# Eight-core encoder block: token positions spread by a matmul, rotation angles computed while x arrives, x tiles 0 and 1 loaded singly, low products per k tile, K's halves swapped first

## The chip, the cores and the metric

The kernel runs on the 8 cores of one Trainium2 chip, with one program and no exchange between cores. A time is the device time in microseconds (us) of the slowest core; the time of a kernel is the median of several runs. Engines: TensorE (PE; PEld is its weight load), VectorE (DVE), ScalarE (ACT), GpSimd (POOL), SyncE (SP, which here only issues weight loads).

## The reference

One block over 2048 tokens with 1024 features, cut to what matters here:

```python
u = rms_norm(h, g_pre_mix)
z_glu, q, k, v, z_gate = split(u @ w_in)
a, b = split(z_glu)
c = causal_depthwise_conv(a * sigmoid(b), conv_dw_w, conv_dw_b)      # 31 taps, 512 channels
y_conv = silu(layer_norm(c)) @ w_conv_out
ang = positions[..., None] * 10000 ** (-arange(32) / 32)
q, k = rope(q, cos(ang), sin(ang)), rope(k, cos(ang), sin(ang))      # t1*cos - t2*sin, t2*cos + t1*sin
y_attn = sliding_window_sink_attention(q, k, v) @ w_attn_out
...                                                                  # gates, w_out, ConvGLU mixer, embedding gate
```

## The kernel before

Each core owns 256 tokens and takes 128 tokens ahead of them, so its window is 384 tokens wide. Activations lie with features on partitions, so `x_win` has 8 tiles of 128 features by 384 tokens. Weights come as a stream of blocks of 128x1024 (eight 128x128 tiles, 512 KB), issued by SP into a ring of 8 slots; block n is loaded when block n-8 has been used. To keep float32 accuracy each operand is split in a rounded part and a rest: ACT rounds a weight block (`w_hi`), POOL subtracts (`w_lo`), ACT and DVE do the same with x (`u_hi`, `u_lo`), and each product is three matmuls, hi by hi, hi by lo and lo by hi ("low products" are those with `w_lo`).

The order on each engine is written out by hand; an engine runs its list in order and stops at each semaphore that is not there yet. The stretch that matters is the first 60 us:

- **GLU.** Blocks 0 to 3 hold the first four output tiles of the GLU projection by k tile (`by_tile` with `in_halves`), so TensorE can start when the first x tiles are there. ACT's list alternates between `x_tiles(k)` (two `u_hi`), `round_half` (half a weight block each) and squares of x (`x_squares`). Blocks 4 to 7 hold the other four tiles.
- **Norm of x.** DVE adds the squares (`x_sum`, `x_total`), one matmul with ones sums them over partitions (`x_sums`), ACT takes the root (`root`, which writes `r_row` and its square), DVE refines it (`norm_root`, three steps) into `r_x`. `glu_scale(j)` multiplies GLU tile pair j by `r_x`, ACT's `glu_gate(j)` takes the sigmoid, `glu(j)` multiplies.
- **Angles.** `angle_start` (four DVE operations) and `angle_rest` (five) reduce position times frequency; ACT's `sines` writes `sin_t` and `cos_t`; `trig_scale` multiplies both by `r_x`.
- **Rotation.** QKV blocks 8 to 13 are K, four pairs of query heads, V, with `full_block`. `rope_swap(j)` (ACT) writes the swapped halves, `rope(j)` (DVE) combines. TensorE starts query pair 3 (QKV block 4) only after `rope_done` 1 (K rotated), and V after `rope_done` 3, because they reuse the PSUM banks.
- **Conv taps.** The 31-tap convolution is 30 DVE operations per tile, put between other work by `taps(n)`; the first tap is ACT's `first_tap`.

The two waits of TensorE on the rotation are these lines:

```python
            for j in range(PAIRS + 2):
                if j < PAIRS:
                    pe.wait_ge(glu_done, (2, 2, 4, 4)[j])
                else:
                    pe.wait_ge(rope_done, (1, 3)[j - PAIRS])
```

After QKV come the gate projections (`gate_a_block`, `gate_b_block`) with the attention between them, the output projections, the mixer and the embedding gate.

Of the kernel before, what the change touches and what calls it, by code (L numbers as in the profile page):

```python
# [104 lines left out]
for _name, _n in (("g_pre_mix", KD_), ("conv_w", NC * TAPS), ("conv_b", NC), ("ln_g", NC), ("ln_b", NC),  # L105
                  ("g_post_mix", KD_), ("g_pre_ffn", KD_), ("ffn_w", NF * FTAPS), ("ffn_b", NF), ("g_post_ffn", KD_),
                  ("sinks", 2 * PAIRS), ("halo_sinks", 2), ("inv_freq", 1), ("sin_sign", 1), ("half_pi", 1),
                  ("eps", 1), ("before_mask", 1), ("before_kept", 1)):
    _col(_name, _n)
NCOL = sum(w for _, w in COLS.values())  # L110

# [12 lines left out]
def build_kernel(nc, x, p, positions, weights, columns, identity, out):  # L124
    with ExitStack() as ctx:
# [72 lines left out]
        pos_i = before_ffn("pos_i", [P, W], I32)  # L198
# [34 lines left out]
        X_RUN = 6, 7  # L233
        GLU_BANK = (1, 3), (0, 2), (4, 5), (1, 3)
# [60 lines left out]

        turns = bank(X_RUN[0], W)

# [23 lines left out]
        x_loaded = [sem(f"x_loaded_{k}") for k in range(KD_ // 2)]  # L321
        half_loaded = [sem(f"half_loaded_{n}") for n in range(IN_HALVES)]
# [45 lines left out]
        def _(sp):  # L368
# [16 lines left out]
            sp.dma_start(col[:, KD_:], columns[:, KD_:]).then_inc(const_loaded, 16)  # L385
            sp.dma_start(pos_i[:, :], positions[0:1, :].broadcast_to([P, W])).then_inc(pos_loaded, 16)
            for n in range(4, SLOTS):
                load_block(n)
# [7 lines left out]
        def _(pool):  # L396
# [4 lines left out]
            def rest_of_block(n):  # L401
                slot = n % SLOTS
                if n < 4:
# [24 lines left out]
        def _(act):  # L428
# [35 lines left out]

            def warm_root():
# [37 lines left out]
            def first_tap(j):  # L503

                act.wait_ge(glu_done, j + 1)
                copy(conv_acc[:, j], conv_in[:, j, 0:T], ACT.Identity, bias=column("conv_b", j),
# [183 lines left out]
            warm_root()  # L690
            act.wait_ge(gains_loaded, 16)
            round_half(0, 0)
            x_tiles(0)
# [8 lines left out]
            x_squares(3)  # L702
            round_blocks(B_GLU + 6)
            act.wait_ge(const_loaded, 16)
            root(X, X_SUM, D, W)
            for j in range(NC):
                glu_gate(j)
                if j == NC - 1:
                    sines()
                if j == 1:  # L710
                    first_tap(0)
                    first_tap(1)
                round_blocks(B_GLU + 2 * j + SLOTS)
# [109 lines left out]
        def _(pe):  # L823
# [14 lines left out]
            def by_tile(n0, banks, hi, lo, cols, hi_there, lo_there, depth=8, rests_last=False,  # L838
# [10 lines left out]

                def rests(i):  # L850
                    pe.wait_ge(*split(n0 + i))
                    for k in range(i * per_block, (i + 1) * per_block):
                        for o in range(n):
                            last = products(i, w_lo, o, k, hi, stop=(k == depth - 1))
                    last.then_inc(block_done, 1)

                for i in range(blocks):
# [13 lines left out]
                    if not rests_last:  # L871
# [218 lines left out]
            warm_up(4)  # L1090
            by_tile(B_GLU, GLU_BANK[0] + GLU_BANK[1], u_hi, u_lo, [GLU_COLS] * 4, u_hi_ready, u_lo_ready, in_halves=True)
            x_sums()
            for j in range(2, NC):
                if j == 3:
# [68 lines left out]
        def _(dve):  # L1163
# [58 lines left out]

            def angle_start():
                dve.wait_ge(const_loaded, 16)
                dve.wait_ge(pos_loaded, 16)
                trig_link(V.tensor_copy(turns, pos_i[:, :]))
                trig_link(V.tensor_scalar(angle[:, :], turns, column("inv_freq"), None, ALU.mult))
# [3 lines left out]
            def angle_rest():  # L1231
# [3 lines left out]
                trig_link(V.scalar_tensor_tensor(r, turns, -C2, r, ALU.mult, ALU.add))  # L1235
# [555 lines left out]
```

## Time and profile before

| | |
|---|---|
| median of 3 runs (lowest to highest) | 396.61 us (396.53 to 396.8) |
| the profiled execution's own time | 395.82 us |
| its span, slowest core (core 7) | 394.0 us |
| spans of the 8 cores | 391.2 to 394.0 us |
| PE busy | 380.1 us, 96% of the span, 3051 matmul records |
| POOL, ACT, DVE busy | 321.0, 240.6, 234.5 us |
| read from HBM | 66.20 MB, 171 GB/s over the span |

A float32 matmul of this kernel has two records. The span runs from the first to the last instruction of a core; the time has 1.8 us more around it. PEclk is the clock that was granted to TensorE, 1.00 for 2.4 GHz and 0.50 for 1.2 GHz; a stretch before the first entry of that record reads 1.00 whatever it was. Times of rows are us from the span's start on core 7.

### The profile page before, as it was taken

The numbers are of one execution on the slowest core, as the hardware profiler recorded it, in microseconds if no ns is written. First come the engines' busy times: TensorE is split into PE (matmuls) and PEld (weight loads), VectorE is DVE, ScalarE is ACT, GpSimd is POOL, SyncE is SP. The second block draws the span as 40 slices with busy tenths as digits, with TensorE's granted clock in tenths as the row PEclk, the third lists the DMA queues.
The fourth block names the chain that finished last, engine by engine and source line by source line (L and its number), as shares of the span: only waits on it lengthen the run. The fifth ranks groups of instructions, "written<-read, shape, count | busy, mean of one in ns | idle before, by whom it ended". The sixth has DMA issues, their size and how long they took to land.

```text
span 394.0 us, 7849 instructions; the slowest of 8 cores (391.2 to 394.0 us)
## 1 busy us (share of the span) xinstructions
PE 380.1 (96%) x3051; PEld 371.5 (94%) x3051; DVE 234.5 (60%) x533; ACT 240.6 (61%) x441; POOL 321.0 (81%) x300
## 2 busy tenths in 40 slices
PE   6999979999999999997999999999999999999996
PEld 3989969999999999997999999999999999999996
DVE  1399998998988643499456777755553002111942
ACT  3677596799597844781645655666666234447741
POOL 1777897579999796996369999999999798699950
PEclk9899999999999999999899999999999999999999
DMA  7997543445356656546366565655555565566111
GB/s 188 320 305 215 162 160 109 158 150 157 127 160 167 209 167 204 166 136 185 107 167 205 171 201 171 192 182 177 198 166 206 168 201 175 198 174 199 69 42 67
DMA packets 20340, 67.75 MB, mean 172 GB/s; under 512 B 2384, under 2 KB 3792, under 8 KB 20304
## 3 DMA queue, kind: packets, MB, share of 16 engines
q1 hardware_dynamic: 18432, 64.63, 52.5%
q10 hardware_dynamic: 1872, 2.63, 2.3%
q8 instruction: 24, 0.39, 0.5%
q14 instruction: 12, 0.10, 0.1%
HBM read 66.20 MB, written 1.05 MB: 171 GB/s over the span
## 4 chain that ended last, share of the span: by engine, by line
PE 79%; DVE 11%; DMA 4%; ACT 3%; issue 2%; SPq 0%; DVEq 0%; ACTq 0%
PE ps L831 16%; PE ps L835 16%; PE ps L832 16%; PE ps L847 14%; DMA w_stage<-in_weights 4%; PE ps L1082 3%; PE ps L1083 3%; PE ps L1081 3%; DVE ps L1261 2%; DVE ps L1182 2%; PE ps L1032 1%; PE ps L1011 1%; PE ps L1027 1%; PE ps L1005 1%; PE ps L1004 1%
## 5 line engine op out<-in xcount | busy, mean ns | idle before, releaser
L412 POOL TENSOR_TENSOR w_lo<-w_stage,w_hi 128x512 fp32r<-128x512 f32 (+1 forms) x294 | 319.0, 1126 | 58.2 <-ACT w_hi L437 46.9
L437 ACT ACTIVATE w_hi<-w_stage 128x1024 fp32r<-128x1024 f32 x114 | 115.9, 1051 | 34.5 <-PE ps L847 18.4
L831 PE MATMUL ps<-y_hi,w_hi 128*128 128x258 f32 (+1 forms) x384 | 94.4, 283 | 0.0
L832 PE MATMUL ps<-y_lo,w_hi 128*128 128x258 f32 (+1 forms) x384 | 94.3, 283 | 0.0
L831 PEld LDWEIGHTS ps<-y_hi,w_hi 128*128 128x128 f32 x384 | 73.1, 190 | 0.1
L832 PEld LDWEIGHTS ps<-y_lo,w_hi 128*128 128x128 f32 x384 | 72.7, 189 | 0.1
L835 PE MATMUL ps<-y_hi,w_lo 128*128 128x258 f32 (+1 forms) x384 | 54.2, 284 | 0.0
L835 PEld LDWEIGHTS ps<-y_hi,w_lo 128*128 128x128 f32 x384 | 49.9, 191 | 0.0
L831 PE MATMUL ps<-u_hi,w_hi 128*128 128x258 f32 (+1 forms) x176 | 45.6, 293 | 2.9 <-DVE q_block L1308 1.6
L1261 DVE SCALAR_TENSOR_TENSOR ps<-conv_in,col,ps 128x258 f32<-128x258 f32 x112 | 46.6, 483 | 0.1
L832 PE MATMUL ps<-u_lo,w_hi 128*128 128x258 f32 (+1 forms) x176 | 44.4, 286 | 0.0
L831 PEld LDWEIGHTS ps<-u_hi,w_hi 128*128 128x128 f32 x176 | 33.1, 188 | 4.6 <-DVE q_block L1308 1.8
L832 PEld LDWEIGHTS ps<-u_lo,w_hi 128*128 128x128 f32 x176 | 33.1, 188 | 0.0
L1434 DVE COPY acc<-ps 128x256 f32<-128x256 f32 x7 | 2.9, 420 | 43.9 <-PE ps L847 28.4
L1474 DVE SCALAR_TENSOR_TENSOR g_conv<-ps,col,g_conv 128x256 f32<-128x256 f32 x22 | 10.7, 484 | 26.5 <-ACT g_conv L653 26.5
L835 PE MATMUL ps<-u_hi,w_lo 128*128 128x258 f32 (+1 forms) x176 | 25.4, 286 | 0.0
L1082 PE MATMUL ps<-f_lo,w_hi 128*128 128x256 f32 x88 | 24.8, 281 | 0.0
L1083 PE MATMUL ps<-f_hi,w_lo 128*128 128x256 f32 x88 | 24.7, 281 | 0.0
L1081 PE MATMUL ps<-f_hi,w_hi 128*128 128x256 f32 x88 | 24.6, 280 | 0.0
L835 PEld LDWEIGHTS ps<-u_hi,w_lo 128*128 128x128 f32 x176 | 23.2, 188 | 0.0
L656 ACT ACTIVATE g_act<-g_conv 128x256 f32<-128x256 f32 x22 | 9.2, 419 | 22.5 <-DVE g_conv L1477 22.5
L653 ACT ACTIVATE g_conv<-ps,col 128x256 f32<-128x256 f32 x22 | 12.2, 557 | 7.4 <-DVE ps L1472 7.4
(224 smaller groups left out, 718.8 us busy)
## 6 DMA issues: line engine op xcount, KB each, us to landing
w_stage<-in_weights SPq DMA_DIRECT2D x120, 512.0 KB, 3.7
x_win<-in_x ACTq DMA_DIRECT2D x4, 384.0 KB, 10.4
w_stage<-in_weights SPq DMA_DIRECT2D x4, 256.0 KB, 7.6
out_h<-x_win ACTq DMA_DIRECT2D x8, 128.0 KB, 1.9
p_feat<-in_p SPq DMA_DIRECT2D x1, 256.0 KB, 16.3
pos_i<-in_positions SPq DMA_DIRECT2D x1, 192.0 KB, 14.2
col<-in_columns SPq DMA_DIRECT2D x1, 132.0 KB, 14.5
ident<-in_identity SPq DMA_DIRECT2D x1, 64.0 KB, 16.8
```

The source lines that it names most:

```text
L412: last = nc.gpsimd.tensor_tensor(w_lo[:, slot, part], w_stage[:, slot, part], w_hi[:, slot, part].bitcast(F32), ALU.subtract)
L437: copy(w_hi[:, n % SLOTS], w_stage[:, n % SLOTS], ACT.Copy).then_inc(hi_ready["act"], 1)
L653: copy(g_conv[:, t % 2], ps[:, up_bank(t)[0], REACH:T], ACT.Identity, bias=column("ffn_b", t), scale=column("ffn_w", FTAPS * t + 2)).then_ ...
L831: nc.tensor.matmul(to, w_hi[:, slot, k], hi[:, k, cols], start=(k == 0), stop=False)
L832: nc.tensor.matmul(to, w_hi[:, slot, k], lo[:, k, cols], start=False, stop=False)
L835: last = nc.tensor.matmul(to, w_lo[:, slot, k], hi[:, k, cols], start=False, stop=(k == 7))
L847: return nc.tensor.matmul(bank(banks[o], width), w[:, (n0 + i) % SLOTS, k % per_block * n + o], x[:, k, cols[o]], start=start, stop=stop)
L1081: nc.tensor.matmul(to, w_hi[:, slot, at % 8], f_hi[:, k], start=(k == 0), stop=False)
L1082: nc.tensor.matmul(to, w_hi[:, slot, at % 8], f_lo[:, k], start=False, stop=False)
L1083: last = nc.tensor.matmul(to, w_lo[:, slot, at % 8], f_hi[:, k], start=False, stop=(k == NF - 1))
L1261: V.scalar_tensor_tensor(dst, src, column("conv_w", t + j * TAPS), old, ALU.mult, ALU.add).then_inc(conv_tap, 1)
L1474: V.scalar_tensor_tensor(g_conv[:, n], gate[:, 1:1 + OWN], column("ffn_w", FTAPS * t + 1), g_conv[:, n], ALU.mult, ALU.add).then_inc(tap1_ ...
```

## The change

The parts of it, in the order of the program:

- The column array is put in another order, so that ACT's small first load holds the frequencies and constants too (12 columns in place of 8); the rest of it (260 columns) is loaded by SP after weight block 4, before it was 264 columns after block 3.
- Positions were loaded by SP as a broadcast to 128 partitions (192 KB). Now ACT loads one row of 384, DVE converts it to float (`positions_float`), and a matmul with a row of ones spreads it over the partitions in PSUM (`spread_positions`), between the second and third of the four warm-up matmuls.
- x tiles 0 and 1 are loaded by a DMA each, where they were one DMA together; ACT starts on tile 0 when it is there.
- The angle operations on DVE go between the first `u_rest`, ahead of the sums of squares. ACT loads the sine table at the start, takes the sines behind the squares of x, and only then loads the table of the root.
- In the first half of GLU the low products of a k tile follow its other products directly; POOL signals after half a block (`lo_half`).
- First taps of conv tiles 0 and 1 go to PSUM. In ACT's list no weight blocks are rounded between the last `glu_gate` and K's `rope_swap`. The taps between DVE's other work are dealt out differently (37 by the end of the rotation, 34 before).

```diff
+            ANGLE_BANK = 4, 5
-            for n in range(4, SLOTS):
+            load_block(4)
+            sp.dma_start(col[:, EARLY:], columns[:, EARLY:]).then_inc(const_loaded, 16)
+            for n in range(5, SLOTS):
...
+                        last.then_inc(lo_half, 1)
...
-            act.dma_start(col[:, 0:KD_], columns[:, 0:KD_]).then_inc(gains_loaded, 16)
-            for k in range(KD_ // 2):
+            act.dma_start(col[:, 0:EARLY], columns[:, 0:EARLY]).then_inc(gains_loaded, 16)
+            act.dma_start(pos_i[:, :], positions[0:1, :]).then_inc(pos_loaded, 16)
+            act.dma_start(x_win[:, 0], x[:, 0]).then_inc(x0_loaded, 16)
+            act.dma_start(x_win[:, 1], x[:, 1]).then_inc(x_loaded[0], 16)
+            for k in range(1, KD_ // 2):
                 load_x(k)
...
             x_squares(3)
+            sines()
+            round_blocks(B_GLU + 5)
+            warm_root()
+            root(X, X_SUM, D, W)
             round_blocks(B_GLU + 6)
-            act.wait_ge(const_loaded, 16)
-            root(X, X_SUM, D, W)
             for j in range(NC):
                 glu_gate(j)
-                if j == NC - 1:
-                    sines()
...
-                round_blocks(B_GLU + 2 * j + SLOTS)
+                if j < NC - 1:
+                    round_blocks(B_GLU + 2 * j + SLOTS)
...
+                        if in_halves:
+                            if k % 2:
+                                pe.wait_ge(*split(n0 + i))
+                            else:
+                                pe.wait_ge(lo_half, i + 1)
+                            rests_of(i, k)
...
+            def spread_positions():
+                pe.wait_ge(pos_float, 1)
+                nc.tensor.matmul(pos_rows, ones[0:1, :], pos_f[:, :], start=True, stop=True).then_inc(pos_spread, 1)
...
+            def positions_float():
+                dve.wait_ge(pos_loaded, 16)
+                V.tensor_copy(pos_f[:, :], pos_i[:, :]).then_inc(pos_float, 1)
...
-            dve.wait_ge(gains_loaded, 16)
-            for f in range(KD_):
+            positions_float()
+            angle_start()
+            u_rest(0)
+            angle_reduced()
+            u_rest(1)
+            angle_rest()
+            for f in range(2, KD_):
                 u_rest(f)
...
             x_total()
-            angle_start()
             norm_root(X, X_SUM, D, W, r_x[:, :])
             glu_scale(0)
             glu(0)
-            angle_rest()
             glu_scale(1)
             glu(1)
```

On ACT, from the last squares of x (`x_sq`) to the first sigmoid (`glu_sg`), there stood before:

```order
L495 ACTIVATE x_sq<-x_win 128x768 x3
L437 ACTIVATE w_hi<-w_stage 128x1024 x2
L460 ACTIVATE r_row<-ps,col 128x384
L463 ACTIVATE r_sq<-r_row 128x384
L501 ACT_TABLE_LOAD
L501 ACTIVATE glu_sg<-ps 128x288
```

and now stands:

```order
L505 ACTIVATE x_sq<-x_win 128x768 x3
L522 ACTIVATE sin_t<-trig,col 128x384
L524 ACTIVATE cos_t<-trig,col 128x384
L444 ACTIVATE w_hi<-w_stage 128x1024
L476 ACT_TABLE_LOAD
L476 ACTIVATE warmed<-ones 128x1
L467 ACTIVATE r_row<-ps,col 128x384
L470 ACTIVATE r_sq<-r_row 128x384
L444 ACTIVATE w_hi<-w_stage 128x1024
L511 ACT_TABLE_LOAD
L511 ACTIVATE glu_sg<-ps 128x288
```

The sines, a table load and the one-element operation that forces it have come in front of the root; one of two weight roundings has gone behind it.

On ACT, from the last sigmoid of GLU to the first two swaps (`ps<-ps`, 384 wide for K), there stood before:

```order
L501 ACTIVATE glu_sg<-ps 128x288
L511 ACT_TABLE_LOAD
L511 ACTIVATE sin_t<-trig,col 128x384
L513 ACTIVATE cos_t<-trig,col 128x384
L437 ACTIVATE w_hi<-w_stage 128x1024 x2
L523 ACTIVATE ps<-ps 32x384 x4
L523 ACTIVATE ps<-ps 32x258 x4
```

and now stands:

```order
L511 ACTIVATE glu_sg<-ps 128x288
L534 ACTIVATE ps<-ps 32x384 x4
L444 ACTIVATE w_hi<-w_stage 128x1024 x2
L534 ACTIVATE ps<-ps 32x258 x4
```

K's swap follows the last sigmoid directly, and the two roundings stand behind it.

On DVE, from the last operation of the sums of squares (`ssum<-ssum,ps`) to the second GLU pair, there stood before:

```order
L1226 CAST ps<-pos_i 128x384
L1227 TENSOR_SCALAR angle<-ps,col 128x384
L1228 TENSOR_SCALAR ps<-angle 128x384
L1229 TENSOR_SCALAR ps<-ps 128x384
L1191 TENSOR_SCALAR ps<-ps 128x384
L1194 TENSOR_TENSOR ps<-ps,r_sq 128x384
L1196 SCALAR_TENSOR_TENSOR r_x<-ps,r_row 128x384
L1278 TENSOR_TENSOR ps<-ps,r_x 128x288 x2
L1283 TENSOR_TENSOR conv_in<-ps,glu_sg 128x288
L1234 SCALAR_TENSOR_TENSOR trig<-ps,angle 128x384
L1235 SCALAR_TENSOR_TENSOR trig<-ps,trig 128x384
```

and now stands:

```order
L1251 TENSOR_TENSOR ssum<-ssum,ps 128x384
L1228 TENSOR_SCALAR ps<-ps 128x384
L1231 TENSOR_TENSOR ps<-ps,r_sq 128x384
L1233 SCALAR_TENSOR_TENSOR r_x<-ps,r_row 128x384
L1320 TENSOR_TENSOR ps<-ps,r_x 128x288 x2
L1325 TENSOR_TENSOR conv_in<-ps,glu_sg 128x288
L1320 TENSOR_TENSOR ps<-ps,r_x 128x288 x2
L1325 TENSOR_TENSOR conv_in<-ps,glu_sg 128x288
```

The nine angle operations are gone from here; they now stand at the head of DVE's list, around `u_lo` of x tiles 0 and 1.

## Rows read from the trace of the kernel before

**Rows 1.** The list of cores: span, and mean granted clock of TensorE.

```profile
core 3: 391.2 us, clock 1.000
...
core 7: 394.0 us, clock 0.991
```

**Rows 2.** Timeline of PE, core 7: start, duration, engine, line, operation, [idle before, releaser].

```profile
1.46 5.21 PE L888 MATMUL ps<-warm,ones 128*128 128x384 f32 x8 [1.46 <-DVE warm L1520]
9.13 0.85 PE L847 MATMUL ps<-u_hi,w_hi 128*128 128x288 f32 x4 [2.46 <-ACT u_hi L475]
...
14.01 0.69 PE L847 MATMUL ps<-u_hi,w_hi 128*128 128x288 f32 x4
...
25.20 0.91 PE L897 MATMUL ps<-ssum,ones 128*128 128x384 f32 x2 [0.90 <-DVE ssum L1214]
...
52.91 0.39 PE L831 MATMUL ps<-u_hi,w_hi 128*128 128x258 f32 x1 [1.27 <-DVE kT L1305]
...
57.68 0.44 PE L831 MATMUL ps<-u_hi,w_hi 128*128 128x384 f32 x1 [1.64 <-DVE q_block L1308]
```

**Rows 3.** Stretches of core 7: from:to, length, then busy us of each engine, PEclk, DMA share, GB/s.

```profile
9.84:13.05 3.21, 3.21 (x14) 3.21 (x14) 1.89 (x3) 1.81 (x4) 2.44 (x4) 0.50 0.91 248
25.20:51.64 26.44, 26.44 (x194) 25.97 (x194) 24.65 (x52) 17.31 (x26) 22.06 (x18) 1.00 0.67 203
57.68:180.00 122.32, 122.24 (x1004) 118.71 (x1005) 93.10 (x235) 91.02 (x202) 105.91 (x111) 1.00 0.52 161
180.00:190.00 10.00, 7.81 (x53) 7.42 (x52) 7.43 (x9) 0.90 (x2) 3.71 (x3) 0.86 0.50 142
```

**Rows 4.** Timeline of ACT, core 7.

```profile
14.33 1.12 ACT L475 ACTIVATE u_hi<-x_win,col 128x384 fp32r<-128x384 f32 x2 [0.64 <-DMA x_win<-in_x]
16.46 1.15 ACT L487 ACTIVATE w_hi<-w_stage 128x512 fp32r<-128x512 f32 x2 [1.01 <-DMA w_stage<-in_weights]
...
18.35 1.11 ACT L475 ACTIVATE u_hi<-x_win,col 128x384 fp32r<-128x384 f32 x2
...
20.40 2.31 ACT L495 ACTIVATE x_sq<-x_win 128x768 f32<-128x768 f32 x3
...
26.21 0.58 ACT L460 ACTIVATE r_row<-ps,col 128x384 f32<-128x384 f32 x1 [1.61 <-PE ps L897]
...
44.50 0.41 ACT L501 ACTIVATE glu_sg<-ps 128x288 f32<-128x288 f32 x1 [4.54 <-DVE ps L1278]
44.93 1.28 ACT L511 ACT_TABLE_LOAD   x1
46.22 0.62 ACT L511 ACTIVATE sin_t<-trig,col 128x384 f32<-128x384 f32 x1
...
49.27 3.33 ACT L523 ACTIVATE ps<-ps 32x384 f32<-32x384 f32 x8
```

**Rows 5.** Timeline of DVE, core 7.

```profile
18.98 2.77 DVE L1201 SCALAR_TENSOR_TENSOR u_lo<-x_win,col,u_hi 128x384 fp32r<-128x384 f32 x2 [2.84 <-ACT u_hi L475]
...
25.06 0.56 DVE L1226 CAST ps<-pos_i 128x384 f32<-128x384 int32 x1
...
30.79 0.56 DVE L1234 SCALAR_TENSOR_TENSOR trig<-ps,angle 128x384 f32<-128x384 f32 x1
...
40.06 4.03 DVE L1261 SCALAR_TENSOR_TENSOR ps<-conv_in,col,ps 128x258 f32<-128x258 f32 x10
```

**Rows 6.** DMA queues, 4 to 11 us: SP's queue is q1, ACT's is q10.

```profile
q10 hardware_dynamic: 348, 0.97, 57.5%
q1 hardware_dynamic: 339, 0.63, 42.1%
```

**Rows 7.** DMA issues, 0 to 60 us: tile, engine, count, size, median us to landing.

```profile
pos_i<-in_positions SPq DMA_DIRECT2D x1, 192.0 KB, 14.2
...
col<-in_columns ACTq DMA_DIRECT2D x1, 4.0 KB, 3.1
```

**Rows 8.** Timeline of POOL, core 7: the rests of weight blocks 4 and 5.

```profile
23.73 5.01 POOL L412 TENSOR_TENSOR w_lo<-w_stage,w_hi 128x512 fp32r<-128x512 f32 x4 [0.82 <-ACT w_hi L437]
```

More of the change, by code:

```diff
@@ L294, in small @@
             return ps[:, CONV_BANK + 1, small_at[0] - n:small_at[0]]
-        turns = bank(X_RUN[0], W)
+        pos_rows, turns = bank(ANGLE_BANK[0], W), bank(ANGLE_BANK[1], W)
         s_max, s_m = small(2 * PAIRS), small(2 * PAIRS)
@@ L402, in rest_of_block @@
                 slot = n % SLOTS
+                last = None
                 if n < 4:
@@ L463, in root, with warm_sine @@
                 copy(r_sq[:, 0:n], r_row[:, 0:n], ACT.Square).then_inc(row_square, 1)
+            def warm_sine():
+                copy(warmed[:, :], ones[:, 0:1], ACT.Sin)
             def warm_root():
@@ L505, in first_tap @@
                 act.wait_ge(glu_done, j + 1)
-                copy(conv_acc[:, j], conv_in[:, j, 0:T], ACT.Identity, bias=column("conv_b", j),
+                to = bank(CONV_BANK + j) if j < 2 else conv_acc[:, j]
+                copy(to, conv_in[:, j, 0:T], ACT.Identity, bias=column("conv_b", j),
                      scale=column("conv_w", j * TAPS)).then_inc(conv_begun, 1)
@@ L848, in products, with rests_of @@
                                             x[:, k, cols[o]], start=start, stop=stop)
+                def rests_of(i, k):
+                    for o in range(n):
+                        last = products(i, w_lo, o, k, hi, stop=(k == depth - 1))
+                    if k == (i + 1) * per_block - 1:
+                        last.then_inc(block_done, 1)
                 def rests(i):
@@ L852, in rests @@
                     for k in range(i * per_block, (i + 1) * per_block):
-                        for o in range(n):
-                            last = products(i, w_lo, o, k, hi, stop=(k == depth - 1))
-                    last.then_inc(block_done, 1)
+                        rests_of(i, k)
                 for i in range(blocks):
@@ L870, in by_tile @@
                             products(i, w_hi, o, k, lo)
-                    if not rests_last:
+                        if in_halves:
[3 more added lines that the diff above has]
+                                pe.wait_ge(lo_half, i + 1)
+                            rests_of(i, k)
+                    if not (rests_last or in_halves):
                         rests(i)
@@ L1089, in _ @@
             pe.wait_ge(setup, SETUPS)
-            warm_up(4)
+            warm_up(2)
+            spread_positions()
+            warm_up(2)
             by_tile(B_GLU, GLU_BANK[0] + GLU_BANK[1], u_hi, u_lo, [GLU_COLS] * 4, u_hi_ready, u_lo_ready, in_halves=True)
@@ L1093, in _ @@
             for j in range(2, NC):
-                if j == 3:
+                if j == 2:
+                    pe.wait_ge(trig_ready, 2)
+                else:
                     pe.wait_ge(glu_done, 1)
@@ L1221, in trig_link, with angle_reduced @@
                 dve.wait_ge(trig_step, trig_steps[0])
+            def positions_float():
+                dve.wait_ge(pos_loaded, 16)
+                V.tensor_copy(pos_f[:, :], pos_i[:, :]).then_inc(pos_float, 1)
             def angle_start():
[L1224 to L1227, printed above, removed]
+                dve.wait_ge(gains_loaded, 16)
+                dve.wait_ge(pos_spread, 1)
+                trig_link(V.tensor_scalar(angle[:, :], pos_rows, column("inv_freq"), None, ALU.mult))
                 trig_link(V.tensor_scalar(turns, angle[:, :], float(1 / TWO_PI), MAGIC, ALU.mult, ALU.add))
                 trig_link(V.tensor_scalar(turns, turns, -MAGIC, None, ALU.add))
-            def angle_rest():
+            def angle_reduced():
                 r = trig[:, 0]
@@ L1530, in _ @@
             glu(0)
-            angle_rest()
             glu_scale(1)
             glu(1)
-            taps(1)
-            glu_scale(2)
-            taps(4)
-            glu(2)
-            taps(10)
-            glu_scale(3)
+            dve.wait_ge(const_loaded, 16)
+            taps(2)
+            glu_scale(2)
+            taps(2)
+            glu(2)
+            taps(12)
+            glu_scale(3)
+            taps(1)
             glu(3)
-            taps(6)
             trig_scale()
-            taps(4)
+            taps(8)
             for j in range(PAIRS + 1):
                 rope(j)
-                taps(3 if j < PAIRS - 1 else 0)
+                taps(3 if j < PAIRS else 0)
             value_out()
```

26 lines of the change are left out of this document (17 added, 9 removed).

## Prediction

> **What bounds the kernel now.** I read the list of cores first, then the timeline of TensorE, and then what its waits wait for. Core 7 is the slowest at 394.0 us [rows 1] and stands for all in the sum. Its TensorE waits at five places that matter. Four lie before 58 us: 2.46 us until the first `u_hi`, 0.90 before the matmul that sums the squares (`x_sums`, at 25.20), 1.27 for K rotated, 1.64 for the third rotation [rows 2]. The fifth lies at 180 to 190 us and is not touched. Between `x_sums` and the wait for K TensorE is busy 26.44 of 26.44 us, and from V's start at 57.68 to 180 us 122.24 of 122.32 [rows 3]. So from `x_sums` on every microsecond counts, and what V's start gains, the end gains: each later block is loaded and rounded against TensorE's own progress.
>
> Ahead of `x_sums` it is otherwise. The matmul follows DVE's last addition, this follows the last squares (20.40 to 22.71), these follow the last `u_hi` (18.35 to 19.46), and ACT's list comes down to there from two landings, x tiles 4 and 5 at 14.33 and weight block 2 at 16.46 [rows 4]. TensorE has 0.90 us over [rows 2]. There the bound is DMA and ACT.
>
> **What goes.** The nine angle operations leave DVE's list behind `x_sums`: four began at 25.06, five at 30.79, 0.6 us apart [rows 5]. DVE is the bound of the rotations: in 25.20 to 51.64 it is busy 24.65 us [rows 3]. Of the first four only what lay behind the root's arrival counts: `r_row` starts at 26.21 and takes 0.58 [rows 4], so the refinement could have begun at 26.8 and began behind the four at 27.5, which is 0.7. The other five count in full, 3.0. Before K is rotated there stand 25 taps of 0.4 us [rows 5] before and after (1+4+10+6+4 against 2+2+12+1+8), and nine more up to the third rotation in both; that cancels. So counted from the start of `r_row` K is rotated 3.7 us earlier: 52.9 - 26.2 - 3.7 = 23.0 us behind it, and the third rotation, before at 57.6, 27.7 us behind it [rows 2].
>
> ACT's part of it goes too: from the last sigmoid's end at 44.91 to K's swap at 49.27 lie 4.36 us of table load, sines and two roundings [rows 4]. The swap now waits only for K's product, and the roundings behind it have blocks in hand, since nothing in TensorE waits for weights in this stretch.
>
> **What is added ahead of the root.** Between squares and root ACT now has the two sines (0.62 each), one rounding (at most the 1.15 that a block took in two halves), a table load (1.28) and a one-element operation [rows 4]: 3.5 us behind the squares where they overlap a little. That is where `r_row` began before (22.71 to 26.21), waiting for the sum matmul. It fits, with nothing to spare; so `r_row` starts 3.5 behind the squares in either case.
>
> The load before the sines starts 0.02 us behind the sigmoid's end (44.50 + 0.41), and the sine 0.01 behind the load's [rows 4]; by these rows a switch of tables costs the load alone. The Trainium skill ("ScalarE: Activation LUTs", What ACT_TABLE_LOAD costs) adds a drain of about 1.38 us to each switch; an estimate by it puts this kernel at 395.5, for the reason given with the rivals.
>
> **x tiles 0 and 1 single.** From 4 to 11 us ACT's queue moved 348 packets and SP's 339, though x packets hold more bytes [rows 6]: the queues take turns by packet. Pairs of x tiles (3 KB packets) so travel packet for packet with half blocks (2 KB, as many packets): x 0, 1 with the second half of block 0, x 2, 3 and x 4, 5 with the halves of block 1, x 6, 7 with block 2. Single tiles have as many packets each as a pair had, so each x piece now travels one weight piece later: x 0 and x 1 in the place of two pairs, x 4, 5 with block 2, x 6, 7 with block 3. So x tile 0 comes sooner, but tiles 4, 5 land about when block 2 landed, 16.4 in place of 14.33. ACT then has its two `u_hi` (about 1.0) to do before it rounds block 2, which it began at 16.46 [rows 4]. All behind it is 0.95 later: last `u_hi` to 20.4, squares to 23.65. Tiles 6, 7 must be there at 19.3; block 3, with which they travel, was there by then: its rounding fitted between 19.46 and 20.40.
>
> `x_sums` follows 0.95 later if DVE keeps its distance. The other end: DVE took 2.77 us for the last two `u_lo`, where another operation of that kind and width takes 0.56 [rows 5]; undisturbed, it would only have three additions of 0.56 behind the squares, and the matmul would come at 25.35, 0.15 later. The rigid shift is nearest to the rows; I take 0.8, `x_sums` at 26.0. `r_row` then starts at about 27.1.
>
> **The two waits.** K is rotated at 27.1 + 23.0 = 50.1; TensorE asks for it at 26.0 + 26.44 = 52.4. The third rotation is there at 54.8; QKV block 4 takes 3.1 us (52.91 to 56.04), so V asks at 55.6. Both waits go, with 2.3 and 0.8 us to spare. Late next is weight block 5. It is rounded behind root and square (27.1 + 0.58 + 0.58 + 1.0 = 29.3) and POOL takes two halves of 1.25 [rows 8], to 31.8. TensorE, whose next blocks are 3.2 us long (GLU, 12.8 us in four), asks for block 5 some 3.9 us behind `x_sums`, at 29.9, as block 4's products stand between, and for its low products 16 products on, at about 32.1. If `x_sums` comes early while ACT stays late, this waits 0.3 us at most; I take 0.1.
>
> **What costs nothing.** The single position row, the conversion of one partition and the matmul with one row are in no trace. The conversion is bounded by that of 128 partitions, 0.56 [rows 5], and by nothing. The row's landing is near the columns' 3.1 us on the same queue [rows 7], so at 4.3; then conversion, spreading matmul and two warm-ups of 1.3 us each (5.21 for four [rows 2]; the spreading is as wide) bring TensorE's first product to about 8.8, bounds 7 to 9.7, against 9.13. This start is covered: TensorE does six k tiles in 14.01 to 24.30, 1.7 each [rows 2], has four pieces to wait for anyway, and ends at about 24.8, ahead of `x_sums`. Uncovered it would cost what exceeds 26.0. The same cover takes the low products per k tile (same count; each may wait for POOL) and the seven issues on ACT in place of five, which end before x lands. Loading 192 KB less on SP brings blocks 4 to 7 earlier, for which ACT does not wait on this core. First taps in PSUM: the same operations.
>
> **The sum.** -1.27 - 1.64 + 0.8 + 0.1 = -2.0 us. The profiled execution's own 395.82 becomes 393.8; the median of the runs shown is 0.8 above that execution, so **394.6 us**. Own range of this case: 394.0 (sums 0.15 later) to 395.4 (sums 0.95 later, third rotation missing its margin by some tenths).
>
> **Rivals.**
> - *The sums do not come later.* If x keeps its landings, by SP's queue running dry of earlier pieces, the full 2.9 is gained, and up to 0.4 us of TensorE's 0.90 wait with it: 393.3 to 393.7. Against it speak the equal packet counts.
> - *Tables drain.* The switch to the root's table is made with squares, sines and a rounding just behind it in ACT, and could cost its 1.28 twice over: `r_row` at 28.4, block 5 rounded at 30.6 for 29.9, POOL's halves at 33.1 for 32.1, so some 0.9 more wait, 395.5; both other waits stay gone or within 0.5. Against it speaks the row at 44.93, with no gap on either side [rows 4]. The page on ScalarE named above is where such a drain stands.
> - *TensorE's clock falls.* Before, 2.46 us without work were followed by half clock from 9.84 to 13.05 [rows 2, 3], and the 2.2 us in 180 to 190 by a mean of 0.86 on this core, while core 3 shows 1.000 throughout [rows 1]; the 0.90 us at 24.3 were followed by none. After the change TensorE has k tiles 0 and 1 done by about 12.6 and waits some 1.7 us for the two next `u_hi` and ACT's half of block 1 behind them, and some 1.2 us before `x_sums`. A fall before 20 us is covered; one behind `x_sums` costs half of 3.2 us: 394.6 + 1.6 = 396.2, no measurable change.
> - *Positions hold two queues* (the other side). The conversion is now first in DVE's list, ahead of every `u_lo`, and the spreading matmul stands ahead of every product in TensorE's. Before, positions took 14.2 us to land [rows 7], in a place where nobody waited. First product = landing + 4.5 (0.56 and three times 1.3). Eight k tiles of 1.7 must end by 26.0, so a first product at 12.4 and a landing at 7.9 are free; from 9.9 on the 2.0 us are used up, from 10.7 on it is slower by more than can be told from none; at 12 it is 394.6 + 4.1 = 398.7. For it speaks that one row now stands ahead of all; against, the 3.1 us of the columns.
>
> **How the numbers follow.** Forecast 0.55, sums not later 0.13, tables drain 0.05, clock 0.17, positions 0.10. A measurement of this kernel tells about 0.2%, 0.8 us, from no change: under 395.8 is faster, over 397.4 slower. Forecast, early sums and drain are faster (0.73), the clock's case is within (0.17), positions slower (0.10). The range reaches from the early sums to just over the clock's case, 393.3 to 396.4; what is left out is mainly the positions.
>
> **What would show it.** In TensorE's timeline the waits before QKV block 4 and V are gone and V starts near 55.6; `x_sums` stands near 26.0, with a wait in front of it that is no smaller than before. ACT's `u_hi` of tiles 4 and 5 waits for DMA until about 16.4. A table load stands between the sines and `r_row` with no gap, and `r_row` starts near 27.1. PEclk stays at 1.00 from 14 us to the wait at 180. Wrong it is if `x_sums` comes past 27, if a product of GLU waits for `w_hi` or `w_lo` of block 5 by more than 0.3 us, or if V still waits for DVE.

## The result, and the profile after

The changed kernel is slower: ratio 1.0147 to the kernel before (95% interval 1.0096 to 1.0199). Its runs scatter, 397.83 to 403.8 us, where those of before lie within 395.6 to 396.8; the median of all is 403.63 for 396.57 (the run at 411.57, in which two neighbouring cores show a mean clock of 0.93, is left out of the ratio, as are such runs below). I had forecast 394.6. The profiled execution took 403.46.

The list of cores of the changed kernel: span, and mean granted clock.

```profile
core 0: 396.2 us, clock 0.991
...
core 6: 401.7 us, clock 0.981
core 7: 393.3 us, clock 1.000
```

One core makes the time. Core 7, the slowest before [rows 1], gained 0.7 us; core 6 was at 393.0 and lost 8.7. Of the other runs core 6 has 402.0 us in the one at 403.8, and 391.2 in the one at 397.83, so the loss is not there in every run. TensorE of core 6, and then of core 7, at the places of [rows 2]:

```profile
59.93 0.58 PE L850 MATMUL ps<-u_hi,w_hi 128*128 128x258 f32 x1 [7.87 <-DVE kT L1347]
...
65.26 0.45 PE L850 MATMUL ps<-u_hi,w_hi 128*128 128x384 f32 x1
```

```profile
8.80 0.76 PE L866 MATMUL ps<-u_hi,w_hi 128*128 128x288 f32 x4 [1.12 <-ACT u_hi L485]
...
26.45 0.88 PE L930 MATMUL ps<-ssum,ones 128*128 128x384 f32 x2
56.67 0.44 PE L850 MATMUL ps<-u_hi,w_hi 128*128 128x384 f32 x1 [0.89 <-DVE q_block L1350]
```

On core 6 the wait for K, which was to vanish, is 7.87 us; after this idle time TensorE works at half clock (granted 0.52 in 55.6 to 65.8), so that QKV block 4 takes 5.3 us for 3.1. V starts at 65.26; before it was 56.55 on this core, and these 8.7 us are the loss of the span. On core 7 V starts 1.0 us sooner than before, not 2.0. VectorE of core 6 at the scaling of the angles:

```profile
43.57 11.04 DVE L1332 TENSOR_TENSOR cos_t<-cos_t,r_x 128x384 f32<-128x384 f32 x1
54.53 0.55 DVE L1333 TENSOR_TENSOR sin_t<-sin_t,r_x 128x384 f32<-128x384 f32 x1
```

A multiplication of 0.55 us takes 11.04, with nothing in front of it and no semaphore named. GpSimd of core 6 over the same time, and ScalarE's first wait in it:

```profile
29.00 25.20 POOL L419 TENSOR_TENSOR w_lo<-w_stage,w_hi 128x512 fp32r<-128x512 f32 x20 [0.98 <-ACT w_hi L444]
62.46 2.52 POOL L419 TENSOR_TENSOR w_lo<-w_stage,w_hi 128x512 fp32r<-128x512 f32 x2 [8.27 <-ACT w_hi L444]
```

```profile
59.97 1.45 ACT L534 ACTIVATE ps<-ps 32x258 f32<-32x258 f32 x4 [10.22 <-DVE kT L1347]
```

Twenty rests run back to back until 54.20, and `cos_t` ends 0.4 us behind the last. GpSimd stops there because ScalarE, itself waiting for K, rounds no more blocks. On the other cores the same operation is late by less; core 7 with its GpSimd, and core 0:

```profile
44.43 1.05 DVE L1332 TENSOR_TENSOR cos_t<-cos_t,r_x 128x384 f32<-128x384 f32 x1
45.41 1.65 DVE L1333 TENSOR_TENSOR sin_t<-sin_t,r_x 128x384 f32<-128x384 f32 x1
```

```profile
29.86 33.32 POOL L419 TENSOR_TENSOR w_lo<-w_stage,w_hi 128x512 fp32r<-128x512 f32 x26 [0.96 <-ACT w_hi L444]
```

```profile
45.02 3.59 DVE L1332 TENSOR_TENSOR cos_t<-cos_t,r_x 128x384 f32<-128x384 f32 x1
48.53 1.65 DVE L1333 TENSOR_TENSOR sin_t<-sin_t,r_x 128x384 f32<-128x384 f32 x1
```

In the kernel before, VectorE of core 7 at the second tap of a conv tile and at the same scaling, and GpSimd around it:

```profile
35.28 1.28 DVE L1261 SCALAR_TENSOR_TENSOR ps<-conv_in,col,conv_acc 128x258 f32<-128x258 f32 x1
...
47.87 0.55 DVE L1290 TENSOR_TENSOR cos_t<-cos_t,r_x 128x384 f32<-128x384 f32 x1
48.34 0.55 DVE L1291 TENSOR_TENSOR sin_t<-sin_t,r_x 128x384 f32<-128x384 f32 x1
```

```profile
36.90 10.21 POOL L412 TENSOR_TENSOR w_lo<-w_stage,w_hi 128x512 fp32r<-128x512 f32 x8 [0.63 <-ACT w_hi L437]
48.38 10.35 POOL L412 TENSOR_TENSOR w_lo<-w_stage,w_hi 128x512 fp32r<-128x512 f32 x8 [1.26 <-ACT w_hi L437]
```

The scaling fell into GpSimd's only pause between 36.9 and 58.7, which is 47.1 to 48.4. GpSimd ran dry there because ScalarE came late with the next block: it had waited 4.54 us for VectorE ahead of the last sigmoid, and then it loaded the sine table and took the sines [rows 4]. In the changed kernel ScalarE rounds that block 19.7 us behind `x_sums` on core 7, before 22.1, and GpSimd's rests run through (29.86 to 63.18).

That leads to **theory 1**: a VectorE operation that reads two tensors from SBUF (`cos_t` and `r_x`; in the row at 35.28 `conv_in` and `conv_acc`), asked for while GpSimd is at work, has to wait for a boundary between GpSimd's operations and can lose it to the next one. The Trainium skill ("SBUF — State Buffer", SBUF: two separate sides) says that such a VectorE operation and a GpSimd operation share a port pair as an exclusive lock, which whichever starts first keeps for its whole instruction. The rows agree that one blocks the other (0.55 against 1.05 to 11.04 us); waiting past eight boundaries is more than one instruction. **Theory 2**: VectorE was held up at that point of its program for a reason of its own, whatever the operands.

The second loss is in front of `x_sums`, which comes at 26.82 on the mean of the eight cores, where it was 24.55 (2.3 later; 1.25 on core 7). The first product comes at 9.75 on that mean, before 8.99. ScalarE of core 7, for [rows 4]:

```profile
17.07 1.12 ACT L485 ACTIVATE u_hi<-x_win,col 128x384 fp32r<-128x384 f32 x2 [0.42 <-DMA x_win<-in_x]
...
19.96 1.11 ACT L485 ACTIVATE u_hi<-x_win,col 128x384 fp32r<-128x384 f32 x2
...
22.02 2.30 ACT L505 ACTIVATE x_sq<-x_win 128x768 f32<-128x768 f32 x3
...
26.30 1.28 ACT L476 ACT_TABLE_LOAD   x1
27.59 0.20 ACT L476 ACTIVATE warmed<-ones 128x1 f32<-128x1 f32 x1
27.70 0.57 ACT L467 ACTIVATE r_row<-ps,col 128x384 f32<-128x384 f32 x1
```

and the DMA queues in 4 to 11 us, for [rows 6]:

```profile
q1 hardware_dynamic: 405, 0.95, 52.9%
q10 hardware_dynamic: 354, 0.60, 43.4%
```

ScalarE's queue has as many packets as before (354 for 348), with 0.60 MB in them for 0.97.

### The profile page after: what moved, and what is told of

Same layout as the page of the kernel before. It is cut to its first block, busy times and chain, and to the rows that moved or that the text cites. A ratio compares the mean times of both kernels' runs of the same rounds, so it can differ in the third digit from the quotient of the medians.

```text
span 401.7 us, 7857 instructions; the slowest of 8 cores (391.2 to 401.7 us)
## 1 busy us (share of the span) xinstructions
PE 384.6 (96%) x3053; PEld 374.7 (93%) x3053; DVE 243.5 (61%) x533; ACT 240.4 (60%) x442; POOL 321.8 (80%) x300
## 3 DMA queue, kind: packets, MB, share of 16 engines
HBM read 66.00 MB, written 1.05 MB: 167 GB/s over the span
## 4 chain that ended last, share of the span: by engine, by line
PE 79%; DVE 7%; ACT 5%; issue 4%; DMA 3%; ACTq 1%; DVEq 0%
PE ps L850 16%; PE ps L854 16%; PE ps L851 16%; PE ps L866 14%; DMA x_win<-in_x 3%; PE ps L1115 3%; PE ps L1116 3%; PE ps L1114 3%; DVE ps L1219 2%; DVE ps L1303 2%; ACT w_hi L444 1%; PE ps L1065 1%; PE ps L1060 1%; PE ps L1044 1%; PE ps L1037 1%
## 5 line engine op out<-in xcount | busy, mean ns | idle before, releaser
L850 PE MATMUL ps<-u_hi,w_hi 128*128 128x258 f32 (+1 forms) x176 | 47.1, 300 | 7.9 <-DVE kT L1347 7.9
L851 PE MATMUL ps<-u_lo,w_hi 128*128 128x258 f32 (+1 forms) x176 | 45.8, 293 | 0.0
L850 PEld LDWEIGHTS ps<-u_hi,w_hi 128*128 128x128 f32 x176 | 34.3, 195 | 9.4 <-DVE kT L1347 8.1
L851 PEld LDWEIGHTS ps<-u_lo,w_hi 128*128 128x128 f32 x176 | 34.4, 195 | 0.0
L664 ACT ACTIVATE g_conv<-ps,col 128x256 f32<-128x256 f32 x22 | 12.2, 556 | 7.4 <-DVE ps L1514 7.4
```

The lines of the kernel that those rows point to most:

```text
L664: copy(g_conv[:, t % 2], ps[:, up_bank(t)[0], REACH:T], ACT.Identity, bias=column("ffn_b", t), scale=column("ffn_w", FTAPS * t + 2)).then_ ...
L850: nc.tensor.matmul(to, w_hi[:, slot, k], hi[:, k, cols], start=(k == 0), stop=False)
L851: nc.tensor.matmul(to, w_hi[:, slot, k], lo[:, k, cols], start=False, stop=False)
```

## The experiments

"x_sums" and other means below are over the eight cores of the profiled execution; ratios are to the kernel before on the same chip, with 95% intervals.

**The operand in PSUM.** The multiplications stay at the same place in VectorE's list, with one input in PSUM, where ScalarE copies it:

```diff
+                if j == 2:
+                    act.wait_ge(glu_done, 3)
+                    copy(r_x_ps, r_x[:, :], ACT.Copy).then_inc(r_x_kept, 1)
...
-                V.tensor_tensor(cos_t[:, :], cos_t[:, :], r_x[:, :], ALU.mult).then_inc(trig_scaled, 1)
-                V.tensor_tensor(sin_t[:, :], sin_t[:, :], r_x[:, :], ALU.mult).then_inc(trig_scaled, 1)
+                dve.wait_ge(r_x_kept, 1)
+                V.tensor_tensor(cos_t[:, :], cos_t[:, :], r_x_ps, ALU.mult).then_inc(trig_scaled, 1)
+                V.tensor_tensor(sin_t[:, :], sin_t[:, :], r_x_ps, ALU.mult).then_inc(trig_scaled, 1)
...
```

> The changed kernel, but ScalarE copies r_x into a free PSUM bank behind GLU tile pair 2, and the two multiplications that scale cos_t and sin_t read it there; nothing is moved on VectorE, TensorE or GpSimd. Theory 1 (the multiplication had both inputs in SBUF and had to wait while GpSimd's rests ran back to back): cos_t and sin_t take 0.55 us each on all eight cores, the 7.9 us wait for kT on core 6 is gone, TensorE's wait before V is at most 0.1 us, spans of 391 to 393.5, time about 395.2 against 396.6 before. Theory 2 (VectorE was held up at that point of its program for a reason of its own, whatever the operands): a core with 3 to 11 us at that instruction is seen again, time 398 to 404.

Measured: 394.8 us (394.3 to 395.06; the kernel before on this chip 395.64, one comparable run, so no ratio is given), spans 390.5 to 393.1. VectorE and GpSimd of core 6:

```profile
45.39 0.55 DVE L1339 TENSOR_TENSOR cos_t<-cos_t,ps 128x384 f32<-128x384 f32 x1
45.86 0.55 DVE L1340 TENSOR_TENSOR sin_t<-sin_t,ps 128x384 f32<-128x384 f32 x1
```

```profile
30.82 32.78 POOL L420 TENSOR_TENSOR w_lo<-w_stage,w_hi 128x512 fp32r<-128x512 f32 x26 [1.93 <-ACT w_hi L445]
```

0.55 us on all eight cores, in the middle of 32.78 us of rests without a pause. VectorE asks at the same moment of GpSimd's run as in the changed kernel (14.57 us behind its start), so the moment is not what changed. No core waits for K or ahead of V any more; from `x_sums` to V's start it is 29.0 to 29.2 us on every core (before 32.3 on the mean, changed kernel 29.8 to 39.7). Theory 2 falls.

**The kernel before with GpSimd kept busy.** ScalarE's list alone is reordered:

```diff
                 glu_gate(j)
-                if j == NC - 1:
-                    sines()
...
                 round_blocks(B_GLU + 2 * j + SLOTS)
+            sines()
             for j in range(PAIRS + 1):
                 rope_swap(j)
```

> The kernel before, with ScalarE's two sines moved behind the two weight roundings that follow the last sigmoid, so that GpSimd has blocks in hand when VectorE scales cos_t and sin_t. Both theories: the sines end about 2 us later, VectorE waits for them some 1.5 us, K is rotated about 1.1 us later, time about 397.7. Theory 1: on top of that the two multiplications take 2 to 5 us together where they took 1.1 before, on some core up to the end of GpSimd's run of rests; time 399 to 405. Theory 2: they take 0.55 us each.

Core 1, VectorE and GpSimd:

```profile
49.38 0.75 DVE L1289 TENSOR_TENSOR cos_t<-cos_t,r_x 128x384 f32<-128x384 f32 x1 [1.31 <-ACT cos_t L513]
50.06 1.65 DVE L1290 TENSOR_TENSOR sin_t<-sin_t,r_x 128x384 f32<-128x384 f32 x1
```

```profile
37.01 15.83 POOL L412 TENSOR_TENSOR w_lo<-w_stage,w_hi 128x512 fp32r<-128x512 f32 x12 [0.62 <-ACT w_hi L437]
```

The wait appears in the kernel before as soon as the pause goes: 2.4 us for the pair on all eight cores in place of 1.1. The times (397.71 to 398.82) lie under the 399 to 405 that I gave theory 1: every core got the first boundary.

**First taps alone.** The kernel before, with the first taps of conv tiles 0 and 1 in PSUM (run twice; its time is that of the second run):

```diff
-                copy(conv_acc[:, j], conv_in[:, j, 0:T], ACT.Identity, bias=column("conv_b", j),
+                to = bank(CONV_BANK + j) if j < 2 else conv_acc[:, j]
+                copy(to, conv_in[:, j, 0:T], ACT.Identity, bias=column("conv_b", j),
...
-                old = bank(CONV_BANK + j % 2) if t > 1 else conv_acc[:, j]
+                old = bank(CONV_BANK + j % 2) if t > 1 or j < 2 else conv_acc[:, j]
```

> The kernel before, with one part of the change alone: first taps of conv tiles 0 and 1 go to PSUM. Theory 1: the second taps of these tiles, which read conv_in and the first tap both in SBUF, take 0.45 us where they took 1.28, K is rotated 1.0 to 1.5 us sooner, time about 395.3. Theory 2, and my prediction, which priced this part at nothing: they take 1.28 us as before, or VectorE's time is given back elsewhere; time 396.6.

> The kernel before with the first taps of conv tiles 0 and 1 in PSUM once more, for its time, which the earlier run of it did not give. From that run's rows (second taps 0.49 us where they took 1.28; scaling 2.5 us in place of 1.1, since it now falls into GpSimd's run of rests; 31.7 us from x_sums to V's start where it was 32.4): time 0.7 us lower than before, 395.9. Rival, by my prediction: no change, 396.6.

Ratio 0.9977 (0.9967 to 0.9987): faster by 0.9 us; from `x_sums` to V's start it is 31.7 us, 0.6 less than before, so the rows show about two thirds of it. VectorE and GpSimd of core 7 in the second run:

```profile
34.82 0.49 DVE L1262 SCALAR_TENSOR_TENSOR ps<-conv_in,col,ps 128x258 f32<-128x258 f32 x1
...
46.06 0.86 DVE L1291 TENSOR_TENSOR cos_t<-cos_t,r_x 128x384 f32<-128x384 f32 x1
46.84 1.64 DVE L1292 TENSOR_TENSOR sin_t<-sin_t,r_x 128x384 f32<-128x384 f32 x1
```

```profile
36.45 23.33 POOL L412 TENSOR_TENSOR w_lo<-w_stage,w_hi 128x512 fp32r<-128x512 f32 x18 [0.62 <-ACT w_hi L437]
```

The second tap takes 0.49 for 1.28. What VectorE saves also brings ScalarE's last sigmoid, sines and next block 1.4 us sooner against GpSimd's run; the pause closes although the sines are still there, and 1.4 us are lost at the scaling: the same conflict twice. So the pause hung on the whole order of the engines, and not on the sines alone.

**Asked earlier, asked later; the changed kernel again.** One tap (0.4 us) is moved across the scaling:

```diff
-            taps(12)
+            taps(11)
...
             trig_scale()
-            taps(8)
+            taps(9)
```

```diff
+            taps(1)
             trig_scale()
-            taps(8)
+            taps(7)
```

> The changed kernel with one tap moved from ahead of the scaling of cos_t and sin_t to behind it: VectorE asks 0.4 us sooner, about 0.25 us into a GpSimd operation in place of 0.65. Question: in the changed kernel six of eight cores got in at the first boundary between two GpSimd operations, one at the third, one at the ninth. If it is decided by the moment at which VectorE asks within a GpSimd operation, the number of cores with 3 us or more at the first multiplication changes (none on all, or most of them); if it is chance at each boundary, again one to three of eight, and times of 396 to 404.

> The changed kernel with one tap moved from behind the scaling of cos_t and sin_t to ahead of it: VectorE asks 0.4 us later, about 1.05 us into a GpSimd operation, which is near where the kernel before with busy GpSimd asked (0.95, eight of eight in at the first boundary). If the moment decides: all eight in at the first boundary, cos_t 0.6 to 0.8 us and sin_t 1.65, time 395.5 to 397. If it is chance at each boundary: one to three of eight cores with 3 us or more, time 396 to 404.

> The changed kernel as it is, on the chip of these comparisons. By the losses at GpSimd's boundaries seen so far (7 of 24 cores lost two or more where VectorE scales cos_t and sin_t): again some cores with 3.5 us or more at the first multiplication in the profile, the losses in pairs, and times that scatter from 396 to 404, ratio about 1.005 to 1.015. If the 11 us belonged to one core of one chip: no core over 4 us, all times under 398.

Ratios 1.0068 (1.0048 to 1.0087), 1.0031 (1.0012 to 1.0049), 1.0053 (1.0036 to 1.0071). Core 4 of the earlier one, core 0 of the later one:

```profile
45.31 3.97 DVE L1332 TENSOR_TENSOR cos_t<-cos_t,r_x 128x384 f32<-128x384 f32 x1
```

```profile
45.04 3.21 DVE L1332 TENSOR_TENSOR cos_t<-cos_t,r_x 128x384 f32<-128x384 f32 x1
```

VectorE asked 0.27, 0.65 or 1.04 us into the same GpSimd operation, and 2, 2 (again 2) and 3 of 8 cores lost boundaries, always two, once eight: 23 of 32 got the first. So the moment of asking does not decide; on cores 6 and 7 of the changed kernel it is the same, 14.57 us behind the start of GpSimd's run. Nor does the loss of two belong to one core or one chip: it hit core 0 in the first profile, 0 and 4 with the earlier asking, 0, 5 and 6 with the later, and, on another chip than these two, 6 and 7 when the changed kernel was run again. The loss of eight is another matter. It was seen on core 6 in the first profile alone; the repeat has times of 396.79 to 398.01 and in them no core above 396.2, which fits my rival, that the 11 us belong to that core, nearly as well as my forecast, whose 1.005 to 1.015 holds the ratio only by its lower end. Whether it is that core or chance is not shown. It matters for the size: 1.0147 holds that loss, and 1.0053, in the repeat, is the change without it.

**x in pairs; x ahead of positions.** On the kernel with the operand in PSUM, x tiles 0 and 1 in one DMA again (shown), and then that DMA ahead of the positions, with the spreading matmul behind three warm-ups in place of two:

```diff
-            act.dma_start(x_win[:, 0], x[:, 0]).then_inc(x0_loaded, 16)
-            act.dma_start(x_win[:, 1], x[:, 1]).then_inc(x_loaded[0], 16)
-            for k in range(1, KD_ // 2):
+            for k in range(KD_ // 2):
                 load_x(k)
...
```

> As the kernel with the factor in PSUM, and x tiles 0 and 1 again in one DMA. If the single tiles are why x comes late: x tiles 2 to 7 land 2 to 3 us sooner, x_sums 1 to 1.5 us sooner than in that kernel on the median core (about 25.5 for 26.9), time 1 us lower, about 394.2. Rival (the two added DMAs ahead of x on ScalarE's queue, or the later start of ScalarE, make x late): landings of tiles 2 to 7 within 0.5 us of that kernel, and the same time.

> The kernel with the factor in PSUM and x tiles 0 and 1 in one DMA, and that DMA now issued ahead of the positions, with the spreading matmul behind three warm-ups. In that kernel the first u_hi of the cores began at 8.4 to 10.5 us, x_sums stood at 24.8 to 27.5. If the positions ahead of x in ScalarE's queue cost what their issue took (0.5 us): x tiles 0 and 1 land 0.5 us sooner, x_sums 0.3 to 0.5 us sooner on the median core, time 0.3 us lower, 394.4. Rival: the order in the queue makes no difference, and the time is the same to 0.2 us.

Pairs bring the last `u_hi` from 21.1 to 19.8 and x_sums from 26.9 to 26.0, a little less than the 1 to 1.5 us I expected; the time was the same (394.66, expected 394.2), as the slowest core still had x_sums at 27.5. There u_lo, which also reads two tensors from SBUF, took 10.1 us in all, for 7.0 on average before (8.3 on the mean of the cores here). With x ahead of the positions the first `u_hi` starts at 8.1 as before the change, but tiles 2 to 7 land only 0.2 to 0.4 us sooner, and x_sums stays at 26.0 (cores 0, 1, 6 and 7); ratio 0.9950 (0.9934 to 0.9967). The two together leave 1.4 of the 2.3 us.

**Angles behind the first tiles; low products per block.** Both on the kernel just described; in the first the spreading matmul also goes behind the first GLU block:

```diff
-            angle_start()
-            u_rest(0)
-            angle_reduced()
-            u_rest(1)
-            angle_rest()
-            for f in range(2, KD_):
-                u_rest(f)
+            for f in range(4):
+                u_rest(f)
+            angle_start()
+            angle_reduced()
+            u_rest(4)
+            u_rest(5)
+            angle_rest()
+            u_rest(6)
+            u_rest(7)
```

```diff
-                        if in_halves:
...
-                            rests_of(i, k)
-                    if not (rests_last or in_halves):
+                    if not rests_last:
                         rests(i)
```

> The kernel with the factor in PSUM, x tiles 0 and 1 in one DMA and that DMA ahead of the positions; now the spreading matmul stands behind the first GLU block, and VectorE makes the angles between u_lo of tiles 3 and 4 and of tiles 5 and 6, no longer ahead of u_lo of tile 0. In that kernel the first u_hi began at 8.1 us on average as in the kernel before, but the first product at 9.5 (before 9.0), and x_sums stood at 25.9 (before 24.5). If spreading and angles at the head are what holds the first products up: first product at 8.9, x_sums at 25.0 to 25.4, ratio to the kernel before 0.992 to 0.994. Rival: x_sums follows the squares and the landing of tiles 6 and 7, which stay: x_sums at 25.6 to 26, ratio 0.995 as measured for that kernel.

> The kernel with the factor in PSUM and x tiles 0 and 1 in one DMA ahead of the positions, and the low products of the first GLU half again behind a whole block. If the order per k tile costs nothing, as predicted: x_sums within 0.3 us of 25.9 on average, the same time (ratio 0.995). Rival (TensorE's extra waits on GpSimd per k tile, 0.2 us each, add up): x_sums 0.5 us sooner, ratio 0.994 or below.

Both missed. With the angles behind, the first product comes at 8.9 as expected, but x_sums at 27.3, and the ratio is 1.0004 (0.9992 to 1.0016). VectorE of core 7:

```profile
18.50 2.74 DVE L1239 SCALAR_TENSOR_TENSOR u_lo<-x_win,col,u_hi 128x384 fp32r<-128x384 f32 x2
```

VectorE, with 2.7 us for two u_lo beside GpSimd, has no room for angles between 14 and 25 us; the change's place for them, the head, is the better one. Low products per block give 0.9980 (0.9964 to 0.9996) and x_sums at 26.3, where I had said equal or better: no better than per k tile (0.9950 and 26.0, on another chip), and the two intervals just meet.

**Who starts first.** The positions issued by SP ahead of the weights, with x in pairs, with single tiles, and with the small columns there too:

```diff
+            sp.dma_start(pos_i[:, :], positions[0:1, :]).then_inc(pos_loaded, 16)
             for n in range(IN_HALVES):
                 load_half(n, 0)
...
-            act.dma_start(pos_i[:, :], positions[0:1, :]).then_inc(pos_loaded, 16)
...
```

> The kernel with the factor in PSUM and x tiles 0 and 1 in one DMA, and the positions now issued by SP ahead of the first weights, so that x starts 0.5 us sooner and the weights 0.5 us later. If x is late because the weights got a piece ahead of it: x tiles 2 to 7 land 1 to 1.8 us sooner than with the positions ahead of x (12.9, 15.9, 18.6 us on average there), the last u_hi ends at 18.5 to 19, x_sums at 24.6 to 25.2 on average (26.0 there), ratio to the kernel before 0.992 to 0.994. Rival (VectorE's and TensorE's order at the head holds x_sums up): landings sooner, x_sums at 25.7 to 26.2 all the same, ratio 0.995 to 0.997.

> As that kernel, but x tiles 0 and 1 by a DMA each, as in the changed kernel. If the single tiles cost a weight piece of their own, whatever the start: x_sums 0.8 to 1.0 us later than there (25.5 to 26.2 on average), the same price as with the positions ahead of x; ratio 0.002 to 0.0025 higher. Rival (the split only cost because x started late): within 0.3 us of that kernel.

> As the first of these, and the small column array also issued by SP, so that x is the first DMA of ScalarE's queue and the weights start 0.9 us later than in the changed kernel. If the race between the two queues decides: x tiles 0 and 1 at about 7.5 us, tiles 6 and 7 at about 16.5, x_sums at 24.2 to 24.8, ratio 0.990 to 0.993. Rival (now the weights are what comes late: ScalarE waits for half blocks): first product and x_sums no sooner than in the first of these, same time within 0.3 us or slower.

ScalarE of core 7, with the positions ahead of x in its own queue (x in pairs), with them on SP, and with the columns on SP too:

```profile
13.26 1.12 ACT L486 ACTIVATE u_hi<-x_win,col 128x384 fp32r<-128x384 f32 x2 [1.48 <-DMA x_win<-in_x]
...
18.83 1.12 ACT L486 ACTIVATE u_hi<-x_win,col 128x384 fp32r<-128x384 f32 x2 [0.56 <-DMA x_win<-in_x]
```

```profile
10.04 1.12 ACT L487 ACTIVATE u_hi<-x_win,col 128x384 fp32r<-128x384 f32 x2 [1.69 <-DMA x_win<-in_x]
...
16.52 1.15 ACT L499 ACTIVATE w_hi<-w_stage 128x512 fp32r<-128x512 f32 x2 [0.92 <-DMA w_stage<-in_weights]
```

```profile
8.61 0.63 ACT L500 ACTIVATE w_hi<-w_stage 128x512 fp32r<-128x512 f32 x1 [2.71 <-DMA w_stage<-in_weights]
```

One row of 1.5 KB moved from one queue to the other brings x tiles 2 to 7 3 us sooner on average (mean landings 12.7, 15.6, 18.3 to 9.8, 12.2, 15.1; I expected 1 to 1.8), and ScalarE now waits for weights instead. x_sums 25.2 and ratio 0.9922 (0.9905 to 0.9938) are as expected. Single tiles then give 24.3 and 0.9914 (0.9896 to 0.9932; 392.4 us): I expected 0.8 to 1.0 later, it was 0.8 sooner. x tiles 2 to 7 land 1.5 to 1.7 us later than in pairs, but the third to fifth weight pieces 0.8 to 1.8 us sooner (9.8 for 11.6 the third), and the weights were what ScalarE waited for. With x first of all, x lands earlier still (12.3 for the last tiles), but the first half block comes at 8.6 and the first product at 9.7: 0.9935 (0.9914 to 0.9956), no better, as the rival said. The single-tile version beats both kernels; between it and the pairs the intervals overlap.

## Why the prediction was wrong

- **What goes: the step that failed.** "Before K is rotated there stand 25 taps ... that cancels", and K 23.0 us behind `r_row`: it took the two multiplications, not named there, at the 1.1 us they had before. They took 2.7 us on six cores, 5.2 on core 0 and 11.6 on core 6, because GpSimd no longer pauses where they stand. Measured: 24.2 us on core 7, 33.0 on core 6; 22.55 on every core with the operand in PSUM. The mechanism I forecast, earlier rotations by moved angles, is there (29.1 us from x_sums to V, forecast 55.6 - 26.0 = 29.6); the multiplications took it back. No rival of mine had this, and the sum went by core 7 alone, while core 6 made the time. V still waiting for VectorE, on seven cores, is one of the signs that I had named.
- **The sign stood in a row.** I called the 2.77 us for two u_lo [rows 5] a disturbance without asking by whom, and "First taps in PSUM: the same operations" cost nothing. Both read two SBUF tensors beside GpSimd; the first taps alone are worth 0.9 us, while for u_lo it is read from the rows and was not tried by itself.
- **x tiles single: mis-sized.** Turns by packet hold roughly (354 packets to 405, 0.60 MB), but x_sums moved by 1.25 on core 7 and 2.3 on average, not 0.8. The split gives 0.9 of it at that start. I had costed at nothing, as "seven issues on ACT in place of five", that x starts later against the weights: its first DMA is issued at 1.79 us on core 7, before at 1.18, the first weights at 0.74 in both. Moving the row of positions to the other queue is worth 3 us in landings and 0.9 in x_sums; what is left, 0.6 of the 2.3, the runs don't divide between the wider columns and VectorE's angles among the u_lo.
- **What is left without the multiplications' loss.** With the operand in PSUM V starts at 56.0 on the mean of the cores, before at 56.9: 0.9 of the 2.0 us forecast, as x_sums eats the rest. That its 394.8 us lie so near to my 394.6 is in part luck: x_sums came 0.9 later than forecast, and the times before on the chips differ by as much.
- **The waits.** The wait before QKV block 4 is gone on six cores; that ahead of V is 0.6 to 0.9 there. Block 5 held nothing up: TensorE is busy 26.44 of 26.44 us behind x_sums on core 7, so the 0.1 was not needed.
- **Root and tables: as forecast.** The load at 26.30 takes 1.28, the next operation follows at 27.59, `r_row` comes 3.4 us behind the squares (27.70, forecast 27.1). No drain shows. The Trainium skill ("ScalarE: Activation LUTs", What ACT_TABLE_LOAD costs) adds some 1.38 us to a switch; here the measurement decides, and a switch costs its 1.28.
- **Start and clock.** First product at 8.80 on core 7, forecast 8.8; the other cores lie between 8.50 and 10.88, so the exact hit is luck. Core 7 keeps full clock (mean 1.000). The half clock came on core 6, with the 7.87 us wait, not behind `x_sums`: 2.2 us in QKV block 4.

## What to carry to other kernels

Before you move work off an engine, look at what its absence or presence gave to others: here a late ScalarE gave GpSimd the one pause in which VectorE's multiplications of two SBUF tensors ran undisturbed, and every saving that closed the pause cost part of itself. Beside a busy GpSimd, give one of the two inputs a place in PSUM. And where two DMA queues take turns by packet, the order of the first issues decides which stream arrives late: moving a row of 1.5 KB from one queue to the other was worth 3 us.

## What the runs showed of the hardware

- A VectorE operation with two SBUF inputs, asked for during GpSimd's back-to-back rests (1.25 us each), got the first boundary in 23 of 32 cases, lost two in eight, and eight in one (there until GpSimd had nothing left to do); in two other schedules 24 of 24 got the first. The second multiplication, queued directly behind, waited one GpSimd operation wherever GpSimd was still at work (1.63 to 1.66 us for 0.55). What decides at a boundary stays open: the moment of asking, tried at three places, does not.
- With one of the two inputs in PSUM the same multiplication took 0.55 us on all eight cores beside 32.78 us of GpSimd work without a pause.
- On core 6 the idle 7.87 us of TensorE went with half clock (0.52 in 55.6 to 65.8, 1.00 behind); the waits of up to 2.38 us on core 7 before 18 us were followed by none (mean 1.000).
